# Reordering the first norm, the state-space groups and the attention of a three-part kernel

## The chip, the cores and the metric

The kernel runs on one core of a Trainium2 chip. The metric is the device time of one launch in microseconds (us); lower is better. The kernel before takes 2593.23 us, the median of three runs (2591.46 to 2596.20).

## What is computed

A sequence of 512 tokens of width 1024 goes through two blocks. The first has two layers, each a norm, a wide projection, a gated convolution beside eight retention heads with rotary angles, an output projection and a second norm. The second block puts 16 learned tokens ahead (528 rows) and has a state-space mixer, an MLP, an attention with low-rank queries and keys, and another MLP. What matters for the change, cut from the reference:

```python
# first norm, ahead of the first projection; the angles for cos and sin are made meanwhile
h = x * rsqrt(mean(x * x) + eps) * gain

# state-space mixer: 8 groups of 4 heads, chunks of the sequence
y = y_diag + y_off                       # decays exp(a_cs[l] - a_cs[s]), states carried over chunks
y = y + xs * d_skip                      # skip
g = y * silu(z)                          # gate
g = g * rsqrt(mean(g * g) + EPS)         # norm of one group of 256 channels

# attention: 16 heads, taken in 8 pairs
q = rms_norm(rms_norm(q_lat) @ w_q_b)    # 3 latent tiles of 128, then 96 per head
k = rms_norm([rms_norm(kv_lat) @ w_kv_b, k_pe])
p = softmax(mask(q k^T * scale));  o = p v
```

## The kernel before

**Five programs.** Each engine has a program written out by hand, which it runs in order; semaphores hold an instruction until what it needs is there. So the order of the work on an engine is the order of the calls in its program: sync_program (SP, loads), scalar_program (ScalarE), vector_program (VectorE), pool_program (GpSimd), tensor_program (TensorE, PE).

**Weights.** All weights come as 377 units of 128x1024 f32. SP loads unit u as soon as unit u-2 has been lowered (sync_program, line 350). ScalarE rounds it to its high part (act_split, line 1183; from unit 4 on it waits until PE has used unit u-4), GpSimd subtracts to get the low part, in two halves of 128x512 (pool_low, line 371), and PE multiplies hi by hi, hi by lo and lo by hi (pe_unit, line 396, matmuls on line 405). Activations are split into a high and a low part in the same way, the low part mostly by VectorE. LEAD is 3: a unit is split about three units ahead of its use. A "split" below is one such act_split and the GpSimd work that it releases.

**First norm.** For each of eight tiles m ScalarE makes the square and the high part (act_norm_tile), VectorE the low part (dve_norm_low, the L1737 that PE waits for). PE multiplies tile m of the first two units and adds up the squares (pe_units_behind_norm, line 423; pe_norm_sum, line 417). Between the low parts VectorE makes the rotary angles: dve_angles and dve_turns (range steps for the cosine, then the sine), and dve_reduced (line 1795), three long steps that subtract a multiple of two pi and two that clip. ScalarE splits unit 2 ahead of tile 2 and unit 3 ahead of tile 4. SP loads units 0 and 1, x in four parts, then five small constants, then unit 2 and so on.

**State-space stage.** Eight groups of six units (pe_ssd, act_ssd line 1418, dve_ssd line 2261). Per group VectorE multiplies the decays of each head h (dve_ssd_weights), adds the carried state and the skip (dve_ssd_state_y, dve_ssd_skip), copies the projections out of PSUM (dve_ssd_lift), does the convolutions of the next group (dve_ssd_conv), and then goes through dve_ssd_setup (line 2244): gate products of the group that ends (dve_ssd_gated, L2203), the copy of the next z (dve_ssd_gate, L2089), the sum of the two squares for the group's norm (dve_ssd_squares_sum, L2209), the four products of x and dt (dve_ssd_xdt, L2124), and the state scan (dve_ssd_states). dve_ssd_mean copies the mean of the group before. ScalarE, in order: squares, their high part (L1368), a table load, then per head a split and the decay exponentials (act_ssd_decays, line 1391; the exponential from the chunk's start is L1388, in act_ssd_decays_from_start). PE's mask products (pe_ssd_mask, L706) write the PSUM bank that this exponential reads.

**Attention.** The latents come first (pe_latent, line 895, act_latent, dve_latent), with value tiles (pe_v) between them. Then 8 pairs of heads. A pair's query and key blocks are 0 to 5 (queries) and 6, 7 (keys) of pe_pair_block (line 968); the keys' and queries' squares are summed (pe_pair_totals, L1000), VectorE takes the mean and three Newton steps and scales the keys (dve_pair_keys, L2524). Each pair then has 8 steps i (NS = 8): scores (L1025, L1028), the negative maximum (dve_top, line 2528, its last instruction L2538), the exponential on ScalarE (act_exp, L1592), transposition on PE (L1045), the copy of the turned probabilities out of PSUM on ScalarE (act_copy_pt, line 1612, its copy L1618), and the product with the values. VectorE's dve_pair_out (line 2559, L2562) writes mix_lo, the low part of a pair's output. In the last two pairs PE has no next pair to project and does parts (m, n) of the output projection instead, from FILLERS (line 1086): block m of the output, pair n of the input, listed for each m over all pairs but the last two, then the next-to-last pair.

PE's order at the entry (pe_mla, line 1119), with the steps that the change moves:

```python
pe_latent(g, e)
pe_v(g, e, 1, range(0, 2))
for k in range(8):
    pe_pair_block(g, e, 0, k)
pe_v(g, e, 1, range(2, QT + 1))
for half in range(2):
    pe_pair_totals(g, e, 0, half)
for k in range(6):
    pe_pair_block(g, e, 1, k)
```

Of the kernel before, what the change touches and what calls it, by code (L numbers as in the profile page):

```python
# [98 lines left out]
def rs_qk(pair):  # L99
# [23 lines left out]
    "kpe_part", "kpe", "v2_sum", "v2", "q_proj", "q_squared", "k_raw", "kpe_low", "q2",  # L123
# [226 lines left out]
def sync_program(g, e):  # L350
    S = g.S
    for u in range(UNITS):
        if u >= 2:
            e.wait_ge(S["w_lo"], u - 1)
        e.dma_start(g.w_raw[:, u % 2, :], g.ins["weights"][loaded(u)]).then_inc(S[f"load{u % 2}"], 16)
        if u == 1:
            for i in range(4):
                sync_x(g, e, i)
            for to, name in ((g.ident, "ident"), (g.ident16, "ident16"), (g.mask_t, "mask_t"),
                             (g.mask, "mask"), (g.sel, "sel")):  # L360
                e.dma_start(to[:, :], g.ins[name]).then_inc(S["const"], 16)
# [533 lines left out]
def pe_latent(g, e):  # L895
# [38 lines left out]
    pe_v(g, e, 0, range(1, 3))  # L934
    q_total(2)
    pe_v(g, e, 0, range(3, QT + 1))
# [31 lines left out]
def pe_pair_block(g, e, pair, i):  # L968

    S = g.S  # L970
    u = U_PAIRS[pair]
    if i == 0:
        e.wait_ge(S["lat_lo"], 5)
        e.wait_ge(S["w_lo"], u + 1)
        if pair:
            e.wait_ge(S["q_squared"], pair)
            e.wait_ge(S["q2"], pair)
# [6 lines left out]
    if i == 5:  # L984
        mm.then_inc(S["q_proj"], 1)
    if i == 7:
# [99 lines left out]
FILLERS = [(m, n) for m in range(3) for n in range(PAIRS - 2)] + [(m, PAIRS - 2) for m in range(3)]  # L1086
# [32 lines left out]
def pe_mla(g, e):  # L1119
    pe_latent(g, e)  # L1120
    pe_v(g, e, 1, range(0, 2))
    for k in range(8):
        pe_pair_block(g, e, 0, k)
    pe_v(g, e, 1, range(2, QT + 1))
    for half in range(2):
        pe_pair_totals(g, e, 0, half)
    for k in range(6):
# [263 lines left out]
def act_ssd_decays(g, e, grp, h):  # L1391
# [26 lines left out]
def act_ssd(g, e):  # L1418
# [13 lines left out]
    for grp in range(GROUPS):  # L1432
        e.preload_act_table_set("natural_log_exp_and_others")
        for h in range(HG):
            if h == 0:
                act_split(g, e, U_SSD + GROUP * (grp + 1) + LEAD)
# [120 lines left out]
def act_pair_q_squares(g, e, pair):  # L1557
    S = g.S
    e.wait_ge(S["q_proj"], pair + 1)
    if pair:  # L1560
        e.wait_ge(S["qk_total"], pair)
    e.activation(g.square[:, :, 0:SEQ], g.psum[:, 0:2, :],
# [3 lines left out]
def act_pair_keys(g, e, pair):  # L1566
    S = g.S
    e.wait_ge(S["unit"], U_PAIRS[pair] + 1)
    if pair == 0:
        e.wait_ge(S["kpe_total"], 1)  # L1570
    else:
        e.wait_ge(S["qk_total"], pair)
# [11 lines left out]
def act_exp(g, e, i):  # L1584
# [4 lines left out]
    if i >= 2:  # L1589
# [4 lines left out]
                 accum_out=g.total[:, pair % 2, c:c + 1]).then_inc(S["exp2"], 1)  # L1594

# [39 lines left out]
def act_mla(g, e):  # L1635
    act_latent(g, e)
    act_pair_q_squares(g, e, 0)
    act_pair_keys(g, e, 0)
    act_split(g, e, U_V[1] + LEAD)
    act_v(g, e, 1, range(2, QT + 1))  # L1640
    act_split(g, e, U_PAIRS[1] + LEAD)
    act_pair_rsqrt(g, e, 0)
    act_pair_q_squares(g, e, 1)
    for i in range(ALL_STEPS):
# [8 lines left out]
        if i:  # L1653
# [24 lines left out]
def scalar_program(g, e):  # L1678
# [7 lines left out]
    for m in range(KT):  # L1686
        if m == 2:
            act_split(g, e, 2)
        if m == 4:
            act_split(g, e, 3)  # L1690
        if m % 2 == 0:
            e.wait_ge(S[f"x{m // 2}"], 16)
        act_norm_tile(g, e, 0, m)
    act_tables(g, e)
# [100 lines left out]
def dve_reduced(g, e, n, turn, table):  # L1795
# [3 lines left out]
    e.scalar_tensor_tensor(red, whole[:, :], -TWO_PI[0], g.q[:, :], ALU.mult,  # L1799
                           ALU.add).then_inc(S["reduce"], 1)  # L1800
    e.wait_ge(S["reduce"], s + 4)
    e.scalar_tensor_tensor(red, whole[:, :], -TWO_PI[1], red, ALU.mult,
                           ALU.add).then_inc(S["reduce"], 1)
    e.wait_ge(S["reduce"], s + 5)
    e.scalar_tensor_tensor(red, whole[:, :], -TWO_PI[2], red, ALU.mult,
                           ALU.add).then_inc(S["reduce"], 1)
    e.wait_ge(S["reduce"], s + 6)
    e.tensor_scalar(red, red, 2 * np.pi * turn, PI_BELOW, ALU.add,
                    ALU.min).then_inc(S["reduce"], 1)
    e.wait_ge(S["reduce"], s + 7)  # L1810
    e.tensor_scalar(table[:, :], red, -PI_BELOW, None, ALU.max).then_inc(S["angle"], 1)
# [996 lines left out]
```

## Time and profile before

| What | Value |
|---|---|
| median of three runs | 2593.23 us (2591.46 to 2596.20) |
| the profiled execution | 2591.96 us |
| its span in the trace | 2590.2 us |
| its mean granted clock of TensorE | 0.996 |
| TensorE busy | 2523.6 us, 97% |
| TensorE weight loads | 2179.7 us, 84% |
| VectorE busy | 1165.9 us, 45% |
| ScalarE busy | 993.7 us, 38% |
| GpSimd busy | 1016.0 us, 39% |

The profile is of one execution, recorded by the hardware. PE is TensorE, PEld its weight load (which overlaps), DVE is VectorE, ACT ScalarE, POOL GpSimd, SP SyncE; L405 is line 405 of the kernel. A time in a timeline is counted from the start of the span. "[3.08 <-DVE sb_k L2524]" means that the engine had been idle for 3.08 us before the instruction, and that the last thing it waited for was that instruction of VectorE. Matmuls are pipelined: one is issued every 0.23 us while each is shown for 0.4, so a busy PE is not PE at its peak. The granted clock is shown as a share: 1.00 is 2.4 GHz and 0.50 is 1.2 GHz.

### The profile page before, as it was taken

Reading aid. Unit: us, or ns where it says so; the run is one execution under the profiler, and the core shown is the slowest. Engines: PE = TensorE matmul, PEld = TensorE weight load, DVE = VectorE, ACT = ScalarE, POOL = GpSimd, SP = SyncE. Lnnn points to the kernel's source line nnn. Section 1 sums busy time; section 2 is a strip of 40 time slices with the busy share of each in tenths; the row PEclk is TensorE's granted clock in tenths of the full one; section 3 lists DMA queues with packets and bytes.
Section 4 is the critical chain, followed back from the end, with each engine's and each line's share of the span. In section 5 each row is a group of like instructions: output and inputs, shape, how many; then the busy total and the mean of one; then the engine's idle time right before and its main releaser. Section 6 shows DMA issues by size and latency. Waiting matters only on the chain.

```text
span 2590.2 us, 36665 instructions
## 1 busy us (share of the span) xinstructions
PE 2523.6 (97%) x15184; PEld 2179.7 (84%) x15184; DVE 1165.9 (45%) x1688; ACT 993.7 (38%) x1548; POOL 1016.0 (39%) x759
## 2 busy tenths in 40 slices
PE   7999999999999999899999899999999999999999
PEld 5888888778888887899999899999996776788887
DVE  6454452165445423789899533111234554512211
ACT  4333333343333333444444333222335564523321
POOL 3444444334444443243333245444433010544443
PEclk9999999999999999999999999999999999999999
DMA  4333333223333332122222133232322000333332
GB/s 138 101 101 107 94 105 99 90 78 105 110 95 101 107 90 74 58 66 66 66 60 64 58 90 98 90 90 90 90 69 80 17 25 18 98 98 98 92 96 90
DMA packets 63574, 217.68 MB, mean 84 GB/s; under 512 B 8432, under 2 KB 10864, under 8 KB 63408
## 3 DMA queue, kind: packets, MB, share of 16 engines
q1 hardware_dynamic: 57248, 202.05, 26.0%
q10 hardware_dynamic: 6160, 13.28, 1.6%
q8 instruction: 121, 1.98, 0.3%
q14 instruction: 45, 0.37, 0.0%
HBM read 213.20 MB, written 2.10 MB: 83 GB/s over the span
## 4 chain that ended last, share of the span: by engine, by line
PE 84%; DVE 10%; issue 3%; ACT 2%; DMA 0%; POOL 0%; DVEq 0%; ACTq 0%
PE psum L405 74%; DVE sb_mix_lo L2239 1%; DVE sb_xs L2110 1%; PE psum L503 1%; PE psum L521 1%; PE psum L1060 1%; PE psum L663 1%; DVE sb_top L2536 1%; PE psum L417 1%; PE psum L1026 1%; DVE sb_lift L2082 1%; DVE sb_ct L2110 1%; PE psum L1028 0%; PE psum L1005 0%; DVE sb_rinv L1728 0%
## 5 line engine op out<-in xcount | busy, mean ns | idle before, releaser
L378 POOL TENSOR_TENSOR sb_w_lo<-sb_w_raw,sb_w_hi 128x512 fp32r<-128x512 f32 x754 | 1014.9, 1369 | 1551.3 <-ACT sb_w_hi L1189 1550.8
L405 PE MATMUL psum<-sb_h_hi,sb_w_hi 128*128 128x512 f32 (+1 forms) x2648 | 810.1, 347 | 34.9 <-DVE sb_h_lo L1737 21.7
L405 PE MATMUL psum<-sb_h_lo,sb_w_hi 128*128 128x512 f32 (+1 forms) x2648 | 791.2, 340 | 0.0
L405 PE MATMUL psum<-sb_h_hi,sb_w_lo 128*128 128x512 f32 (+1 forms) x2648 | 788.5, 339 | 0.0
L1189 ACT ACTIVATE sb_w_hi<-sb_w_raw 128x1024 fp32r<-128x1024 f32 x377 | 395.8, 1055 | 492.1 <-PE psum L405 326.3
L405 PEld LDWEIGHTS psum<-sb_h_hi,sb_w_hi 128*128 128x128 f32 x2648 | 456.5, 189 | 104.4 <-issue 25.4
L405 PEld LDWEIGHTS psum<-sb_h_lo,sb_w_hi 128*128 128x128 f32 x2648 | 455.4, 189 | 57.7 <-issue 4.1
L405 PEld LDWEIGHTS psum<-sb_h_hi,sb_w_lo 128*128 128x128 f32 x2648 | 455.2, 189 | 56.0
L405 PE MATMUL psum<-sb_mix_hi,sb_w_hi 128*128 128x264 f32 (+1 forms) x1424 | 414.9, 337 | 14.6 <-DVE sb_mix_lo L2562 3.4
L405 PE MATMUL psum<-sb_mix_lo,sb_w_hi 128*128 128x264 f32 (+1 forms) x1424 | 410.3, 334 | 0.0
L405 PE MATMUL psum<-sb_mix_hi,sb_w_lo 128*128 128x264 f32 (+1 forms) x1424 | 408.9, 333 | 0.0
L405 PEld LDWEIGHTS psum<-sb_mix_hi,sb_w_hi 128*128 128x128 f32 x1424 | 241.9, 188 | 49.4 <-issue 8.6
L405 PEld LDWEIGHTS psum<-sb_mix_hi,sb_w_lo 128*128 128x128 f32 x1424 | 241.6, 189 | 26.9
L405 PEld LDWEIGHTS psum<-sb_mix_lo,sb_w_hi 128*128 128x128 f32 x1424 | 241.7, 188 | 25.2
L2375 DVE TENSOR_TENSOR sb_resid<-sb_resid,psum 128x528 f32<-128x528 f32 (+1 forms) x64 | 44.6, 696 | 289.9 <-PE psum L405 289.9
L2365 DVE SCALAR_TENSOR_TENSOR sb_square<-psum,sb_scale 128x528 f32<-128x528 f32 (+1 forms) x64 | 44.7, 699 | 174.0 <-PE psum L405 173.9
L1483 ACT ACTIVATE sb_scaled<-sb_square 128x528 f32<-128x528 f32 (+1 forms) x64 | 40.8, 638 | 210.7 <-DVE sb_square L2365 210.7
L2369 DVE TENSOR_TENSOR sb_mix_lo<-sb_scaled,sb_mix_hi 128x528 fp32r<-128x528 f32 (+1 forms) x64 | 49.3, 771 | 84.2 <-ACT sb_mix_hi L1485 84.2
L1406 ACT ACTIVATE sb_part<-psum,sb_neg_a 88x88 f32<-88x88 f32 x192 | 46.0, 329 | 97.3 <-PE psum L708 94.1
L2536 DVE TENSOR_REDUCE sb_top<-psum 128x1 f32<-128x528 f32 (+2 forms) x64 | 32.4, 506 | 84.9 <-PE psum L1029 84.8
L1937 DVE TENSOR_TENSOR sb_ssq<-sb_ssq,sb_square 128x512 f32<-128x512 f32 x14 | 10.1, 720 | 129.8 <-ACT sb_square L1285 129.8
L1737 DVE SCALAR_TENSOR_TENSOR sb_h_lo<-sb_resid,sb_cols,sb_h_hi 128x512 fp32r<-128x512 f32 (+1 forms) x48 | 46.1, 961 | 46.7 <-ACT sb_h_hi L1205 46.4
(299 smaller groups left out, 2362.5 us busy)
## 6 DMA issues: line engine op xcount, KB each, us to landing
sb_w_raw<-in_weights SPq DMA_DIRECT2D x377, 512.0 KB, 3.6
sb_decay<-in_decay ACTq DMA_DIRECT2D x16, 640.0 KB, 3.8
sb_resid<-in_x SPq DMA_DIRECT2D x4, 512.0 KB, 9.8
sb_s<-in_decay ACTq DMA_DIRECT2D x16, 128.0 KB, 3.9
out<-sb_resid SPq DMA_DIRECT2D x8, 256.0 KB, 2.1
sb_s<-in_positions ACTq DMA_DIRECT2D x1, 256.0 KB, 9.1
sb_cols<-in_cols ACTq DMA_DIRECT2D x1, 158.5 KB, 4.6
sb_table<-in_rope_table ACTq DMA_DIRECT2D x1, 132.0 KB, 3.4
```

The costliest lines, as they stand in the source:

```text
L378: low = e.tensor_tensor(g.w_lo[:, u % 4, at], g.w_raw[:, u % 2, at], g.w_hi[:, u % 4, at].bitcast(F32), ALU.subtract)
L405: mm = e.matmul(g.psum[0:m, at + b, 0:wd], w[:, slot, P * i:P * i + m], xs[:, tile, c:c + wd], start=first and n == 0, stop=last and n == 2)
L417: mm = e.matmul(g.psum[:, 6 + b, 0:w], g.ones[:, :], g.square[:, m % 2, c:c + w], start=m == 0, stop=m == KT - 1)
L1189: e.activation(g.w_hi[:, u % 4, :], g.w_raw[:, u % 2, :], ACT.Copy).then_inc(S["w_hi"], 1)
L1406: a = e.activation(g.part[0:Q, h % 2, Q * j:Q * j + Q], g.flat(at + Q * j, Q)[0:Q], ACT.Exp, bias=g.neg_a[0:Q, j, n:n + 1])
L1483: e.activation(g.scaled[:, m % 2, c], g.square[:, m % 2, c], ACT.Square).then_inc(S["relu_sq"], 1)
L1737: e.scalar_tensor_tensor(g.h_lo[:, m, c], g.resid[:, m, c], g.gain(n, m), g.h_hi[:, m, c].bitcast(F32), ALU.mult, ALU.subtract).then_inc(S ...
L2110: mm = e.scalar_tensor_tensor(out, g.lift[:, i % 2, 3 - part:3 - part + L], g.col("ssd_conv", 4 * ch + 3 - part), out, ALU.mult, ALU.add)
L2365: e.scalar_tensor_tensor(part(g.square[:, m % 2, c]), product(k), 0.0, part(g.scale[:, c]), ALU.max, ALU.mult).then_inc(S["relu"], 1)
L2369: e.tensor_tensor(g.mix_lo[:, m, c], g.scaled[:, m % 2, c], g.mix_hi[:, m, c].bitcast(F32), ALU.subtract).then_inc(S["hidden"], 1)
L2375: e.tensor_tensor(r, r, product(k), ALU.add).then_inc(S["add"], 1)
L2536: e.tensor_reduce(g.top2[:, n:n + 1], g.flat(at, KEYS[t]), AX_X, ALU.max).then_inc(S["top_raw"], 1)
```

## The change

It reorders work in three stages, and changes no arithmetic but the form of one step.

- **First norm.** SP holds the load of unit 2 until the fourth part of x has landed, and issues the constants behind unit 3. ScalarE splits unit 2 after tile 5 and unit 3 after tile 7. VectorE's dve_reduced is cut in two parts and its parts and dve_turns are spread over tiles 2 to 6.
- **State-space.** The first split of a group goes behind that group's decay exponential from the chunk's start. VectorE's copy of the mean goes into dve_ssd_state_y ahead of its second step. The second skip goes ahead of the lift and convolution of head 3. In dve_ssd_setup the copy of z goes ahead of both gate products, and the sum of squares behind the four products of x and dt.
- **Attention.** The third latent total goes ahead of one value tile. Of the first pair the key blocks go ahead of the query blocks, each query block waits for its own latent tile's low part, and one value tile goes behind the pair's totals; ScalarE's and VectorE's sides follow. The negative maximum becomes a tensor_scalar. The turned probabilities of step 6 are copied by VectorE instead of ScalarE. FILLERS puts (1, 0) ahead of (0, 5). In the last pair dve_pair_out comes at step 6 instead of 7. A semaphore is renamed.

```diff
@@ sync_program
+        if u == 2:
+            e.wait_ge(S["x3"], 16)
         e.dma_start(g.w_raw[:, u % 2, :], g.ins["weights"][loaded(u)]).then_inc(S[f"load{u % 2}"], 16)
         if u == 1:
             for i in range(4):
                 sync_x(g, e, i)
+        if u == 3:
             for to, name in ((g.ident, "ident"), (g.ident16, "ident16"), (g.mask_t, "mask_t"),
...
@@ pe_latent
     q_total(1)
-    pe_v(g, e, 0, range(1, 3))
+    pe_v(g, e, 0, range(1, 2))
     q_total(2)
-    pe_v(g, e, 0, range(3, QT + 1))
+    pe_v(g, e, 0, range(2, QT + 1))
@@ pe_pair_block
+    if pair == 0 and i < 3:
+        e.wait_ge(S["lat_lo"], 3 + i)
+    if i == (0 if pair else 6):
+        e.wait_ge(S["w_lo"], u + 1)
+    if pair == 0 and i == 6:
+        e.wait_ge(S["lat"], 5)
+        e.wait_ge(S["mean"], rs_latent(1))
+        e.wait_ge(S["lat_lo"], 2)
     if i == 0:
-        e.wait_ge(S["lat_lo"], 5)
-        e.wait_ge(S["w_lo"], u + 1)
...
@@ FILLERS
-FILLERS = [(m, n) for m in range(3) for n in range(PAIRS - 2)] + [(m, PAIRS - 2) for m in range(3)]
+FILLERS = [(0, n) for n in range(PAIRS - 3)] + [(1, 0), (0, PAIRS - 3)]
+FILLERS += [(1, n) for n in range(1, PAIRS - 2)] + [(2, n) for n in range(PAIRS - 2)]
+FILLERS += [(m, PAIRS - 2) for m in range(3)]
@@ pe_mla
-    for k in range(8):
+    for k in (6, 7, *range(6)):
         pe_pair_block(g, e, 0, k)
-    pe_v(g, e, 1, range(2, QT + 1))
+    pe_v(g, e, 1, range(2, 4))
     for half in range(2):
         pe_pair_totals(g, e, 0, half)
+    pe_v(g, e, 1, range(4, QT + 1))
@@ act_ssd_decays
     if h == 0:
         act_ssd_decays_from_start(g, e, grp, 0)
+        act_split(g, e, U_SSD + GROUP * (grp + 1) + LEAD)
@@ act_ssd
         for h in range(HG):
-            if h == 0:
-                act_split(g, e, U_SSD + GROUP * (grp + 1) + LEAD)
             act_ssd_decays(g, e, grp, h)
...
@@ act_mla
     act_latent(g, e)
+    act_pair_keys(g, e, 0)
     act_pair_q_squares(g, e, 0)
-    act_pair_keys(g, e, 0)
     act_split(g, e, U_V[1] + LEAD)
-    act_v(g, e, 1, range(2, QT + 1))
+    act_v(g, e, 1, range(2, 4))
+    act_pair_rsqrt(g, e, 0)
+    act_v(g, e, 1, range(4, QT + 1))
     act_split(g, e, U_PAIRS[1] + LEAD)
-    act_pair_rsqrt(g, e, 0)
     act_pair_q_squares(g, e, 1)
...
-        if i:
+        if i and (i - 1) % NS != VECTOR_PT:
             act_copy_pt(g, e, i - 1)
@@ scalar_program
     for m in range(KT):
-        if m == 2:
-            act_split(g, e, 2)
-        if m == 4:
-            act_split(g, e, 3)
         if m % 2 == 0:
             e.wait_ge(S[f"x{m // 2}"], 16)
         act_norm_tile(g, e, 0, m)
+        if m == 5:
+            act_split(g, e, 2)
+    act_split(g, e, 3)
@@ dve_ssd_state_y
     e.tensor_tensor(cdec, cdec, g.flat(4 * 512 + 248 + Q, L - Q), ALU.mult).then_inc(S["state_y"], 1)
+    if grp and c == 0:
+        dve_ssd_mean(g, e, grp - 1, 2)
     e.wait_ge(S["state_y"], n)
@@ dve_ssd_setup
     if grp:
+        dve_ssd_gate(g, e, grp, 0)
         dve_ssd_gated(g, e, grp - 1, 0)
-    if grp:
-        dve_ssd_gate(g, e, grp, 0)
         dve_ssd_gated(g, e, grp - 1, 1)
     dve_ssd_cb(g, e, grp)
+    dve_ssd_xdt(g, e, grp, 0)
+    dve_ssd_xdt(g, e, grp, 1)
     if grp:
         dve_ssd_squares_sum(g, e, grp - 1)
-    dve_ssd_xdt(g, e, grp, 0)
-    dve_ssd_xdt(g, e, grp, 1)
@@ dve_ssd
                 dve_ssd_state_y(g, e, grp, 0)
-                if grp:
-                    dve_ssd_mean(g, e, grp - 1, 2)
...
+            if h == 3:
+                dve_ssd_skip(g, e, grp, 1)
             if not last:
                 dve_ssd_lift(g, e, grp + 1, h)
...
-        dve_ssd_skip(g, e, grp, 1)
@@ dve_top
-    e.scalar_tensor_tensor(g.neg_top[:, n:n + 1], g.top2[:, n:n + 1], -1.0, g.q_scale(pair, h, t),
-                           ALU.mult, ALU.mult).then_inc(S["top"], 1)
+    e.tensor_scalar(g.neg_top[:, n:n + 1], g.top2[:, n:n + 1], g.q_scale(pair, h, t), -1.0,
+                    ALU.mult, ALU.mult).then_inc(S["top"], 1)
+VECTOR_PT = 6
+def dve_copy_pt(g, e, i):
+    S = g.S
+    blocks = min(STEPS[i % NS][1] + 2, QT)
+    e.wait_ge(S["p_turned"], i + 1)
+    act_pt_free(g, e, i)
+    e.tensor_copy(g.p_turned(i % NS, 0, blocks), g.psum[:, 6, 0:P * blocks]).then_inc(S["pt"], 1)
@@ dve_mla
         dve_top(g, e, i)
+        if n == VECTOR_PT + 1:
+            dve_copy_pt(g, e, i - 1)
...
-        if pair and n == 7:
+        if pair and n == (7 if more else 6):
             dve_pair_out(g, e, pair - 1)
@@ vector_program
         if m == 2:
-            dve_reduced(g, e, 0, 0.25, g.cos)
+            dve_reduced(g, e, 0, 0.25, g.cos, range(0, 2))
         if m == 3:
+            dve_reduced(g, e, 0, 0.25, g.cos, range(2, 5))
+        if m == 4:
             dve_turns(g, e, 1, 0.0)
-        if m == 4:
-            dve_reduced(g, e, 1, 0.0, g.sin)
+        if m == 5:
+            dve_reduced(g, e, 1, 0.0, g.sin, range(0, 2))
+        if m == 6:
+            dve_reduced(g, e, 1, 0.0, g.sin, range(2, 5))
```

Left out: the renamed semaphore, the waits of act_pair_q_squares and act_pair_keys that go with the new order of pair 0, and the body of dve_reduced, whose five steps are the same and are now picked by the argument steps.

## Rows read from the trace of the kernel before

**Rows 1.** Page, busy time of each engine: us, share of span, instructions.
```profile
PE 2523.6 (97%) x15184; PEld 2179.7 (84%) x15184; DVE 1165.9 (45%) x1688; ACT 993.7 (38%) x1548; POOL 1016.0 (39%) x759
```

**Rows 2.** Timeline, start: start, duration, engine, line, operation, operands, [idle <-releaser].
```profile
18.24 1.02 PE L417 MATMUL psum<-sb_square,sb_ones 128*128 128x512 f32 x2
...
19.34 1.77 DVE L1799 SCALAR_TENSOR_TENSOR sb_s<-sb_k,sb_q 128x512 f32<-128x512 f32 x1
...
26.10 0.80 PE L405 MATMUL psum<-sb_h_hi,sb_w_hi 128*128 128x512 f32 x1 [4.11 <-DVE sb_h_lo L1737]
...
28.01 0.69 DVE L1799 SCALAR_TENSOR_TENSOR sb_s<-sb_k,sb_q 128x512 f32<-128x512 f32 x1
```

**Rows 3.** Windows: us, busy of PE, PEld, DVE, ACT, POOL, granted clock, DMA.
```profile
26.10:30.00 3.90, 3.90 (x9) 2.80 (x9) 3.73 (x7) 0.00 (x0) 0.00 (x0) 0.50 0.18 75
```

**Rows 4.** PE's waits, 1130 to 1440: what waits, for what: total us, times, longest.
```profile
PE psum L405 <- issue: 2.2, 6, 0.4
PE psum L405 <- DVE sb_zs L2089: 1.8, 6, 0.3
```

**Rows 5.** Timeline, entry to attention.
```profile
1968.45 0.69 DVE L1716 TENSOR_SCALAR sb_mean<-psum 128x512 f32<-128x512 f32 x1 [4.71 <-PE psum L913]
...
1977.06 0.80 PE L405 MATMUL psum<-sb_mix_hi,sb_w_hi 128*128 128x512 f32 x1 [3.08 <-DVE sb_mix_lo L2413]
...
1988.35 0.61 PE L1000 MATMUL psum<-sb_ksq,sb_head_rows 128*128 128x264 f32 x2
...
1996.96 0.51 PE L1028 MATMUL psum<-sb_k,sb_q 128*128 128x144 f32 x2 [1.61 <-DVE sb_k L2524]
```

**Rows 6.** PE's waits, 1995 to 2200, the attention loop.
```profile
PE psum L1025 <- ACT sb_p L1592: 4.6, 7, 0.7
PE psum L1045 <- ACT sb_pt L1618: 4.5, 7, 0.7
...
PE psum L405 <- DVE sb_mix_lo L2562: 3.4, 2, 2.5
```

**Rows 7.** The chain that ended last, 0 to 60: start, duration, what.
```profile
39.11 0.86 PE psum L417 x2
39.97 11.14 PE psum L405 x48
```

**Rows 8.** Timeline, setup of one of seven alike state-space groups.
```profile
1223.34 0.70 DVE L2203 TENSOR_TENSOR sb_y<-sb_y,sb_zs 128x528 f32<-128x528 f32 x1
...
1224.58 1.66 DVE L2203 TENSOR_TENSOR sb_y<-sb_y,sb_zs 128x528 f32<-128x528 f32 x1
...
1227.99 0.64 ACT L1368 ACTIVATE sb_square_r<-sb_square 128x528 fp32r<-128x528 f32 x1 [1.07 <-DVE sb_square L2209]
1228.65 1.28 ACT L1433 ACT_TABLE_LOAD   x1
...
1231.07 0.81 DVE L2124 TENSOR_TENSOR sb_xdte<-psum,sb_dte 88x640 f32<-88x640 f32 x1
...
1233.20 0.52 ACT L1388 ACTIVATE sb_cdec<-psum 128x440 f32<-128x440 f32 x1
...
1234.64 0.28 PE L706 MATMUL psum<-sb_rows,sb_sel 96*88 96x264 bf16 x1
```

**Rows 9.** Windows, VectorE's stretch up to the copy of z; columns as in rows 3.
```profile
1192.12:1224.66 32.54, 31.91 (x293) 30.66 (x292) 31.63 (x42) 16.16 (x35) 9.87 (x7) 1.00 0.17 50
```

**Rows 10.** Timeline, VectorE's small steps beside GpSimd, and ScalarE's copy of probabilities.
```profile
1937.93 3.30 POOL L378 TENSOR_TENSOR sb_w_lo<-sb_w_raw,sb_w_hi 128x512 fp32r<-128x512 f32 x2 [16.86 <-ACT sb_w_hi L1189]
1940.81 0.15 DVE L2401 TENSOR_SCALAR sb_cols<-sb_cols 128x1 f32<-128x1 f32 x1
...
2058.82 0.90 DVE L2538 SCALAR_TENSOR_TENSOR sb_neg_top<-sb_top,sb_rinv 128x1 f32<-128x1 f32 x1
...
2062.76 0.16 DVE L2538 SCALAR_TENSOR_TENSOR sb_neg_top<-sb_top,sb_rinv 128x1 f32<-128x1 f32 x1
...
2066.41 0.59 ACT L1618 ACTIVATE sb_pt<-psum 128x512 f32<-128x512 f32 x1
```

More of the change, by code:

```diff
@@ L122 @@
     "lat", "lat_sq", "lat_total", "lat_scaled", "lat_hi", "lat_lo", "q_gain", "kpe_in", "kpe_sq", "kpe_total",
-    "kpe_part", "kpe", "v2_sum", "v2", "q_proj", "q_squared", "k_raw", "kpe_low", "q2",
+    "kpe_part", "kpe", "v2_sum", "v2", "pair_proj", "q_squared", "k_raw", "kpe_low", "q2",
     "turn", "pad", "v_pad", "qk_total", "k_done", "scores2", "top_raw", "top", "exp2", "p_turned",
@@ L983, in pe_pair_block @@
     mm = pe_unit(g, e, u, 0, (g.mix_hi, g.mix_lo), c0, widths, [PAIR_BLOCKS[i]])
-    if i == 5:
-        mm.then_inc(S["q_proj"], 1)
-    if i == 7:
+    if pair == 0 and i == 5:
+        mm.then_inc(S["unit"], 1)
+    elif i == 5 or pair == 0 and i == 7:
+        mm.then_inc(S["pair_proj"], 1)
+    elif i == 7:
         mm.then_inc(S["unit"], 1)
@@ L1558, in act_pair_q_squares @@
     S = g.S
-    e.wait_ge(S["q_proj"], pair + 1)
     if pair:
+        e.wait_ge(S["pair_proj"], pair + 1)
         e.wait_ge(S["qk_total"], pair)
+    else:
+        e.wait_ge(S["unit"], U_PAIRS[0] + 1)
     e.activation(g.square[:, :, 0:SEQ], g.psum[:, 0:2, :],
@@ L1567, in act_pair_keys @@
     S = g.S
-    e.wait_ge(S["unit"], U_PAIRS[pair] + 1)
     if pair == 0:
+        e.wait_ge(S["pair_proj"], 1)
         e.wait_ge(S["kpe_total"], 1)
     else:
+        e.wait_ge(S["unit"], U_PAIRS[pair] + 1)
         e.wait_ge(S["qk_total"], pair)
@@ L1792, in dve_turns, with dve_reduced @@
     e.wait_ge(S["reduce"], s + 3)
-def dve_reduced(g, e, n, turn, table):
+def dve_reduced(g, e, n, turn, table, steps):
     S = g.S
     s, whole, red = 7 * n, g.k, g.s[:, 0:SEQ]
[L1799 to L1811, printed above, removed]
+    for step in steps:
+        if step:
+            e.wait_ge(S["reduce"], s + 3 + step)
+        if step < 3:
+            e.scalar_tensor_tensor(red, whole[:, :], -TWO_PI[step], red if step else g.q[:, :],
+                                   ALU.mult, ALU.add).then_inc(S["reduce"], 1)
+        elif step == 3:
+            e.tensor_scalar(red, red, 2 * np.pi * turn, PI_BELOW, ALU.add,
+                            ALU.min).then_inc(S["reduce"], 1)
+        else:
+            e.tensor_scalar(table[:, :], red, -PI_BELOW, None, ALU.max).then_inc(S["angle"], 1)
 def dve_tables_done(g, e):
```

## The prediction

> **What bounds the kernel now.** I read the page first: TensorE (PE) is busy 2523.6 of 2590.2 us [rows 1], so no reordering on the other engines can win more than its 66.6 us of idle time, plus what a slow clock stretches. Its matmuls are the same before and after. So the second view is who PE waits for, stage by stage, and the third the timeline around each wait. Four places matter, all touched by the change.
>
> The first is the start, with a stall of 4.11 us on the low part of tile 3, and PE at half its clock behind it (0.50 granted, the 1.2 GHz level, where 1.00 is 2.4 GHz) [rows 2, 3]. The second is the state-space stage: in each of six groups PE waits about 0.37 us on "issue" and 0.30 us on the gate product sb_zs [rows 4]. The third is the entry to attention, with 3.08 us on the query latent and 1.61 us on the first keys [rows 5]. The fourth is the attention loop, with seven waits on the exponentials, seven on the copied probabilities and two on mix_lo, 12.5 us together [rows 6]. The two MLPs and the first block's heads hardly wait.
>
> **The start.** The first two tiles end at 19.26 either way [rows 2]: inputs, splits 0 and 1 and the first vector steps don't move. A tile at full clock is six matmuls at 11.14/48 = 0.232 and one sum of 0.86, so 2.25 us [rows 7]. Six more tiles without a stall end at 32.8; before, the last ended at 39.97 [rows 7]. That is the bound: 7.2 us. What must keep up? Before, ScalarE split unit 2 ahead of tile 2, GpSimd took its low part, and the three long angle steps took 1.77 us each beside GpSimd, against 0.69 alone [rows 2]. Now split 2 comes after tile 5, so the cosine's steps run beside an idle GpSimd and are cut in two and three. Walking the queues in their new order, tiles 2 to 6 have their low parts one to five us before PE wants them. Tile 7 hasn't: the low part of tile 6 and one sine step meet GpSimd's unit 2, and the low part of tile 7 (asked for near 30.0, just when unit 3 reaches GpSimd) ends between 30.8 and 31.8, where PE wants it at 30.5. I take 1.0 us for that: 6.2 us gained, ends 5 and 7.2. At nothing I cost three moves. The new wait for x3 on SP's queue has only the loads of units 2 and 3 and the constants behind it; their splits come ten us later. The constants are first wanted by the transposes behind the 48 matmuls, at 51.1 before [rows 7]. Splits 2 and 3 at about 25 and 30 leave GpSimd done by 33, when PE comes to unit 2. If a load were late, PE would wait there.
>
> **State-space groups.** Three moves help, two cost. VectorE's mean moves ahead of the skip sum, so PE's next unit (which reuses the bank that the mean reads) no longer waits 0.37. The gate product moves ahead of one gating product of 0.70 (0.62 from start to start), while the skip step keeps its share of the way, only earlier [rows 8]. VectorE runs almost without a gap up to that gate (31.63 of 32.54 us [rows 9]), so PE, once freed of the 0.37, would only wait longer at the gate: both together give what VectorE's way shortens, 0.62 per group. Against it: the sum of squares moves from a slot where VectorE idled anyway to behind four products, whose last ends at 1231.88 [rows 8]. ScalarE, in order, waits for that sum before its high part (0.64), the table load (1.28) and the decay exponential (0.52) [rows 8]. With 0.70 for the sum this gives 1231.80 + 0.70 + 0.64 + 1.28 + 0.52 and handovers, 1235.05. PE's mask, which waits for that exponential, was issued at 1234.64 [rows 8]: a new hold of about 0.42. The split behind the decay keeps its ScalarE time out of this hold, but it now reaches GpSimd while VectorE scans the states, and two products there wait for GpSimd; a product of two SBUF tensors took 1.66 beside GpSimd and 0.70 alone [rows 8]. I charge 0.1 per group, an estimate between 0 and the 1.0 that one such product costs more. Six full periods win 0.62 - 0.42 - 0.1 = 0.1 each; the first setup loses 0.42 (VectorE wasn't its limit); the last group keeps the mean's 0.4. Sum: 0.5 us gained, ends -3 and +4.
>
> **Entry to attention.** The query total goes ahead of one value tile (six matmuls, 1.4 us), so the mean starts at 1967.05 instead of 1968.45 and the last query low part is there at about 1975.7 instead of 1977.06 [rows 5]. PE ends its value tiles at 1974.0 as before, then does the two key blocks (12 half-width matmuls, 1.4 us, an estimate from half of 0.232), then the queries from 1975.4, each block behind its low part: the 3.08 is gone, and with it the half clock after it. Six query blocks (4.2 us) and two value tiles (2.8 us) bring the totals to 1982.4 instead of 1988.35 [rows 5]. From totals to the first scores took 8.6 us, mean, root, three Newton steps and two key products [rows 5]; that gives 1991.0. But the next split now falls right behind the root, and GpSimd meets the Newton and key products, two of which should wait about 0.97 each [rows 8]. I take 1992.9, a gain of 4.1 us; ends 3 (a third product caught) and 6.0 (none). PE was free 7.0 us after the totals began; with the one value tile that now stands behind them it is free at 1990.8, so its new wait is 2.1 us.
>
> **Attention loop.** In six pairs one 128x1 step that forms the negative maximum took 0.90 instead of 0.16, with GpSimd at work beside it [rows 10]. It becomes a tensor_scalar whose second operand is a per-partition scalar. The nearest row is a 128x1 tensor_scalar within GpSimd's work: 0.15 [rows 10]. So the exponential and PE's wait come 0.73 earlier, 4.4 us in all; if it still waits, nothing. The Trainium skill (SBUF — State Buffer, "SBUF: two separate sides") has VectorE and GpSimd lock a shared port pair for a whole instruction, also for VectorE's two-port modes, and tensor_scalar is named as such a user in VectorE: DVE Perf Modes, "Mode 2×_2P — use both read ports for one tensor"; by that rule the 4.4 us are not won. The 0.15 row speaks against this for one element, though its operands were constants.
>
> Step 6's probabilities are copied by VectorE, beside ScalarE's step 7 exponential instead of behind it. ScalarE's copy took 0.59 and began as that exponential ended [rows 10]; PE will wait for the exponential's end instead, nearly that much earlier, 0.57, six times: 3.4 us. VectorE's copy (about 0.69, as its own read of 128x512 from PSUM in [rows 5]) can begin while that exponential runs. Behind it queue two key products, the out product and the next maximum; that maximum leaves ScalarE's next copy about 0.2 us before PE wants it. If VectorE's copy slips by more than that, part of the 0.57 returns.
>
> The filler that waited for pair 5's mix_lo (the 2.5 us wait, [rows 6]) trades places with one whose input is old. The moved one waits for the same product behind VectorE's copy, about 0.3: 2.3 gained. The last pair's out product moves one step up, ahead of PE's need: 0.9 gained. Sum of the loop: 4.4 + 3.4 + 2.3 + 0.9 = 11.0, ends 6 and 12.
>
> **How the numbers follow.** 6.2 + 0.5 + 4.1 + 11.0 = 21.8 us. The profiled execution took 2591.96 (span 2590.2), and the median shown, 2593.23, lies 1.3 above it; on the profiled base the forecast is 2570.2, rounded to 2570. Its own range is 2565 to 2576, chance 0.60.
>
> **Rivals.** (1) The tensor_scalar still waits for GpSimd, so that part of the change doesn't do what it says: for it, the step still reads SBUF beside GpSimd, as it did when it took 0.90; against it, the 0.15 row. 4.4 us less, 2574.6, chance 0.12. By the Trainium skill's rule named above it comes out this way. (2) The mask's hold is larger, the sum of squares caught by GpSimd and the state scan late: 1.0 us more in seven groups, 2577. For it: GpSimd is busy 9.87 us of such a stretch of VectorE [rows 9]; against: the low part that it works on then should be done by 1231.5. Chance 0.12. (3) The hold doesn't appear, both SSD waits go (0.9 per group, 5 us), and no key product meets GpSimd (1.9): 2563. Chance 0.12. (4) Slower: the same chain, sum, high part, table load, exponential, mask, becomes the limit of the stage. At 0.42 it costs 2.9 us; the whole gain (21.8) is used up when it holds PE 3.5 us in each of seven groups; with 4.2 us it ends at 2597. The chain's parts add to 3.1 us, and the mask was issued 2.8 us after the last product (1231.88 to 1234.64 [rows 8]), so three collisions of 1 us would have to meet each time. Chance 0.02. The last 0.02 is for no measurable change (gains given back in the MLP that follows).
>
> A measurement here tells 0.2%, about 5 us, from no change. Faster by more 0.95, within 0.03, slower 0.02. The range 2562 to 2580 takes in rivals 1 to 3 and the ends of the unknown costs.
>
> **What the profile will show.** Start: no gap over 1.5 us on PE between 12 and 33 us, clock 1.00 throughout after 17, last tile's sum ending at 33 to 34. State-space: period 49.3 instead of 49.4; a wait of PE's mask on the decay exponential of 0.3 to 0.6; none behind the mean. Entry: first scores at about 11 us before the old place (start, groups and entry together), a wait on keys near 2.1. Loop: no negative maximum over 0.2 us; waits on copied probabilities gone, on exponentials 0.1 to 0.3. Wrong it would be made by 1.0 to 1.8 us steps of VectorE at the named places, or by a mask hold over 1 us.

## The result

The changed kernel takes 2574.51 us, the median of four runs (2572.43 to 2575.05), beside 2593.73 before (now four runs too, 2591.46 to 2596.20): a ratio of 0.9926, 95% interval 0.9913 to 0.9938, so 19.2 us less. The forecast was 2570, its own range 2565 to 2576. Its profiled execution has a span of 2572.8 us at a mean granted clock of 0.995, against 2590.2 before: 17.4 us.

Since TensorE executes nearly the same sequence of matmuls in both kernels, the two traces can be laid side by side: the difference of the starts of the same instruction is the changed kernel's lead at that place, and where the lead grows or shrinks is where time went.

| Place | before, us | after, us | lead, us |
|---|---|---|---|
| end of the first norm's eight tiles | 39.97 | 32.17 | 7.80 |
| setup of the first state-space group | 1079.92 | 1073.72 | 6.20 |
| last state-space group, head 1 | 1444.10 | 1436.38 | 7.71 |
| output projection behind it | 1458.69 | 1452.50 | 6.19 |
| first scores of the attention | 1996.96 | 1986.72 | 10.24 |
| last step of the first pair | 2018.35 | 2010.33 | 8.02 |
| last pair, step 0 | 2158.13 | 2144.33 | 13.80 |
| last pair, behind the fillers | 2166.29 | 2149.78 | 16.51 |
| last pair, last step | 2192.92 | 2175.51 | 17.41 |

The lead grows at the four places that the forecast named, and shrinks at places that it didn't: between the first norm and the state-space stage (1.6), behind the last group (1.5) and in the first pair (2.2, net of 0.5 that the first pair's copy gains).

The start is told by the chain of waits (start, duration, what) and VectorE's timeline of the changed kernel (start, duration, engine, line, operation, operands, count):

```profile
32.17 11.12 PE psum L408 x48
```

```profile
22.61 0.68 DVE L1822 SCALAR_TENSOR_TENSOR sb_s<-sb_k,sb_q 128x512 f32<-128x512 f32 x1
...
26.23 1.76 DVE L1822 SCALAR_TENSOR_TENSOR sb_s<-sb_k,sb_s 128x512 f32<-128x512 f32 x1
```

The first row answers to rows 7: the 48 matmuls behind the tiles begin at 32.17 where they began at 39.97. The angle step that took 1.77 [rows 2] takes 0.68. The one that still takes 1.76 runs beside unit 2's low part (GpSimd, 24.48 to 27.45), and no tile waits more than 0.08.

In the state-space stage (TensorE's waits from 1120 to 1433: total us, times, longest; then a timeline of one group's setup) a new wait stands where rows 4 had two others:

```profile
PE psum L709 <- ACT sb_cdec L1402: 1.9, 7, 0.3
PE psum L408 <- DVE sb_zs L2106: 1.0, 6, 0.2
```

```profile
1225.16 0.69 DVE L2228 TENSOR_TENSOR sb_square<-sb_square 128x528 f32<-128x528 f32 x1
...
1225.88 0.65 ACT L1382 ACTIVATE sb_square_r<-sb_square 128x528 fp32r<-128x528 f32 x1 [4.25 <-DVE sb_square L2228]
...
1226.55 1.28 ACT L1448 ACT_TABLE_LOAD   x1
...
1227.84 0.54 ACT L1402 ACTIVATE sb_cdec<-psum 128x440 f32<-128x440 f32 x1
...
1228.43 0.31 PE L709 MATMUL psum<-sb_rows,sb_sel 96*88 96x264 bf16 x1 [0.26 <-ACT sb_cdec L1402]
```

The "issue" wait of 2.2 us is gone, that on the gate product fell from 1.8 to 1.0, and the mask now waits seven times for the decay exponential. The timeline is the chain of the forecast, link by link: sum, high part, table load, exponential, mask. The table load begins 1.9 us ahead of the mask; in rows 8 it began 6.0 ahead.

At the entry to attention (timeline) and in the loop (TensorE's waits from 1985 to 2190, and all 64 negative maxima as one group: smallest, median and largest duration in ns):

```profile
1982.41 2.99 POOL L381 TENSOR_TENSOR sb_w_lo<-sb_w_raw,sb_w_hi 128x512 fp32r<-128x512 f32 x2 [4.38 <-ACT sb_w_hi L1203]
1982.44 1.82 DVE L2521 SCALAR_TENSOR_TENSOR sb_rinv<-sb_newton,sb_rinv 128x536 f32<-128x536 f32 x1
1984.30 1.65 DVE L2536 TENSOR_TENSOR sb_k<-sb_kpe,sb_rinv 64x528 f32<-64x528 f32 x1
...
1986.72 0.51 PE L1039 MATMUL psum<-sb_k,sb_q 128*128 128x144 f32 x2 [2.35 <-DVE sb_k L2541]
```

```profile
PE psum L1039 <- DVE sb_k L2541: 2.4, 1, 2.4
PE psum L1056 <- ACT sb_p L1608: 1.2, 7, 0.2
PE psum L1036 <- ACT sb_p L1608: 0.8, 1, 0.8
PE psum L408 <- POOL sb_w_lo L381: 0.8, 1, 0.8
PE psum L1039 <- ACT sb_p L1608: 0.4, 1, 0.4
PE psum L1056 <- ACT sb_pt L1637: 0.3, 1, 0.3
```

```profile
L2555 DVE TENSOR_SCALAR sb_neg_top<-sb_top,sb_rinv x64: 211/214/216, 1988.4 to 2173.7; 128x1 f32<-128x1 f32 x64
```

The 3.08 us on the query latent [rows 5] is gone; a Newton step and a key product run beside GpSimd and take 1.82 and 1.65, and TensorE waits 2.35 for the keys. The loop's three waits of 12.5 us [rows 6] have become 1.2 and 0.3, and the 0.8 of the first pair; none on mix_lo is left. The 0.8 on GpSimd stands in both kernels, before at 2205.66, outside the window of rows 6. No negative maximum takes longer than 0.216.

What the forecast didn't price is seen in the windows (us, busy time of PE, PEld, DVE, ACT, POOL with counts, granted clock, DMA share, GB/s), for the 4 us behind a wait of 2.81 in the last state-space group, which both kernels have, first of before, then of after:

```profile
1456.04:1460.04 4.00, 3.87 (x32) 3.87 (x33) 0.80 (x3) 1.56 (x7) 0.00 (x0) 1.00 0.48 137
```

```profile
1448.45:1452.45 4.00, 4.00 (x20) 3.91 (x21) 0.56 (x1) 0.47 (x3) 0.00 (x0) 0.57 0.40 135
...
1986.72:1993.72 7.00, 6.18 (x27) 4.45 (x28) 2.47 (x7) 2.49 (x7) 0.00 (x0) 0.61 0.17 65
```

In the same work TensorE executes 32 matmuls at a clock of 1.00 in the one and 20 at a mean of 0.57 in the other. The last row is the 7 us behind the wait for the keys: 0.61. Whether that belongs to the change is what the first experiments ask.

### The profile page after: what moved, and what is told of

The parts are those of the page before. It is cut to its first block, busy times and chain, and to the rows that moved or that the text cites. A ratio compares the mean times of both kernels' runs of the same rounds, so it can differ in the third digit from the quotient of the medians.

```text
span 2572.8 us, 36661 instructions
## 1 busy us (share of the span) xinstructions
PE 2525.3 (98%) x15184; PEld 2181.8 (85%) x15184; DVE 1168.3 (45%) x1696; ACT 988.9 (38%) x1540; POOL 1013.3 (39%) x759
## 4 chain that ended last, share of the span: by engine, by line
PE 85%; DVE 10%; issue 2%; ACT 2%; POOL 0%; DMA 0%; DVEq 0%; SPq 0%; ACTq 0%
PE psum L408 74%; DVE sb_mix_lo L2258 1%; DVE sb_xs L2127 1%; PE psum L1071 1%; PE psum L506 1%; PE psum L524 1%; PE psum L420 1%; DVE sb_ct L2127 1%; PE psum L1039 1%; PE psum L1037 1%; DVE sb_newton L1745 1%; DVE sb_lift L2099 1%; PE psum L1056 1%; PE psum L1016 0%; DVE sb_xdt L2141 0%
```

## The experiments

### Each stage alone

Three kernels take the kernel before and apply the hunks of one stage only.

```diff
e1_start:     hunks of sync_program, scalar_program, dve_reduced, vector_program
e2_groups:    hunks of act_ssd_decays, act_ssd, dve_ssd_state_y, dve_ssd_setup, dve_ssd
e3_attention: the others
```

> The kernel before with the first norm's edits alone. In the changed kernel the first unit stood 7.8 us earlier at the end of the eight tiles and 7.1 earlier after the second layer's norm, where TensorE's clock was at half behind a stall that both kernels have. Theory: the gain is the start's own and is kept to the end, 7 to 8 us, about 2586 beside 2593.7 before. Rival: the shift itself makes the later stalls fall on a slow clock, which gives back 0.7 to 3 us, 2587 to 2589; then the half clock at the second layer's norm and in the last state-space group shows here too, with nothing of theirs edited.

> The kernel before with the state-space edits alone. Theory: per group 0.62 us gained behind the mean, 0.15 at the gate product, 0.43 lost where the mask waits for the decay exponential: 6 times 0.34 gained, 0.43 lost in the first setup and about 0.6 gained in the last, 2.2 us in all, about 2591.5. The half clock in the last group (1.4 us in the changed kernel) appears here too if these edits cause it, and does not if the 7 us shift from the start does. Rival: the new order of VectorE lengthens something behind the stage, no gain.

> The kernel before with the attention edits alone. Theory: entry 4.1 us gained up to the first scores, 2.2 lost behind them at half the clock that follows the wait of 2.35 us for the keys, 1.0 us gained in each of six pairs, 2.7 at the filler and 0.9 at the last output product: 11.3 to 11.8, about 2582. Rival: without the shift of the earlier stages the clock does not fall behind the 2.35 us wait, as it did not behind the 1.61 us wait of the kernel before: 13.5 to 14, about 2580.

| Run | median, us | beside, before | ratio (95%) | gained |
|---|---|---|---|---|
| e1_start | 2588.30 | 2592.08 | 0.9981 (0.9972 to 0.9990) | 3.8 |
| e2_groups | 2591.28 | 2592.08 | 0.9994 (0.9984 to 1.0003) | 0.8 |
| e3_attention | 2581.24 | 2592.08 | 0.9955 (0.9940 to 0.9970) | 10.8 |

The attention comes out where its expectation was. The start gains less than its theory by the medians, within an interval that runs from 2.6 to 7.3 us; the groups' gain can't be told from none (its trace shows the same 0.62 won behind the mean and 0.43 lost at the mask per group as the changed kernel's, and 1.4 us gained over the stage). The three sum to 15.4 beside 19.2 for the whole, which these intervals allow.

The traces say more. First, the kernel before doesn't start alike in each execution: in e2 and e3, whose start is the old one, the 48 matmuls behind the tiles begin at 37.84 and 38.37, where rows 7 have 39.97. With the new start they begin between 31.95 and 33.53 in nine profiles (mean 32.49, against 38.73 for the three old ones). So the start is worth 6.2 us; the 7.8 of the two profiles compared above is a late execution of the kernel before (1.2) beside an early one of after (0.3).

Second, the clock behind the wait of 2.81 us in the last group. This is the row of the 4 us behind it, first of e1, then e2, then e3:

```profile
1449.99:1453.99 4.00, 4.00 (x33) 4.00 (x34) 0.82 (x2) 1.71 (x7) 0.00 (x0) 1.00 0.47 137
```

```profile
1454.25:1458.25 4.00, 4.00 (x20) 3.91 (x21) 0.56 (x1) 0.36 (x2) 0.00 (x0) 0.57 0.42 135
```

```profile
1454.35:1458.35 4.00, 4.00 (x23) 3.90 (x24) 0.56 (x1) 1.18 (x6) 0.00 (x0) 0.68 0.46 135
```

It falls in e3, where nothing ahead of the attention is edited, and not in e1, which has the shift. So neither the shift nor the group edits cause it: it is one of the things that differ between executions of the same code, and the profile of before happened to be without it. Of the twelve profiles with this wait, two (before and e1) show 1.00 behind it, and ten 0.57 to 0.68. The rival of e1's expectation falls in this form: e1's median does lie in the rival's range, and its profile has the half clock at the second layer's norm, but so have e2 and e3, whose start is the old one.

### The chain ahead of the mask

Two kernels start from the changed one. e4 takes the high part out of the chain, e11 puts the sum back to where it was.

```diff
@@ e4_high_later: act_ssd_setup
         act_ssd_squares(g, e, grp - 1)
-        act_ssd_squares_high(g, e, grp - 1)
@@ act_ssd_decays
         act_ssd_decays_from_start(g, e, grp, 0)
+        if grp:
+            act_ssd_squares_high(g, e, grp - 1)
         act_split(g, e, U_SSD + GROUP * (grp + 1) + LEAD)
@@ e11_sum_back: dve_ssd_setup
+    if grp:
+        dve_ssd_squares_sum(g, e, grp - 1)
     dve_ssd_xdt(g, e, grp, 0)
     dve_ssd_xdt(g, e, grp, 1)
-    if grp:
-        dve_ssd_squares_sum(g, e, grp - 1)
```

> The changed kernel, with the high part of the squares (0.64 us on ScalarE) moved behind the decay exponential and ahead of the split. Theory: the new hold of TensorE's mask is the chain sum, high part, table load, exponential; with the sum and the high part out of it the table load ends before the decay rows come from TensorE, the hold of 0.26 us (0.43 from start to start) goes in all seven setups, 3.0 us, about 2571.5. Rival: the exponential is bound by TensorE's rows or the low part on VectorE comes late for the state scan: the hold stays or moves to the state's copy, 2574.5 or more.

> The changed kernel with the sum of the two squares back ahead of the four products of x and dt. Theory: it isn't free there any more: the squares end at 1221.63, GpSimd lowers a weight from 1221.62 on, so the sum takes up to 1.9 us, the four products end 0.4 to 1.3 us later, and TensorE's state products, which wait for them (0.5 us of slack), are held 0 to 0.8 us, while the mask's hold of 0.26 goes: between 3 us better (2571.5) and 3 us worse (2577.5). Rival: VectorE's idle 2.09 us ahead of the products covers the sum wholly, 2571.5, and moving it was a plain loss of the change.

e4 takes 2570.33 us beside 2592.08 (0.9911, 0.9895 to 0.9928). e11 takes 2575.50 beside 2591.32 (0.9939, 0.9924 to 0.9954). The timelines of the same setup, first e4:

```profile
1220.52 1.28 ACT L1449 ACT_TABLE_LOAD   x1
...
1224.77 0.54 ACT L1401 ACTIVATE sb_cdec<-psum 128x440 f32<-128x440 f32 x1 [2.97 <-issue]
1225.20 0.63 ACT L1382 ACTIVATE sb_square_r<-sb_square 128x528 fp32r<-128x528 f32 x1
...
1226.87 0.28 PE L709 MATMUL psum<-sb_rows,sb_sel 96*88 96x264 bf16 x1
```

then e11:

```profile
1219.12 5.51 POOL L381 TENSOR_TENSOR sb_w_lo<-sb_w_raw,sb_w_hi 128x512 fp32r<-128x512 f32 x4 [9.58 <-ACT sb_w_hi L1203]
...
1221.68 1.80 DVE L2228 TENSOR_TENSOR sb_square<-sb_square 128x528 f32<-128x528 f32 x1 [1.79 <-ACT sb_square L1376]
...
1226.82 2.40 PE L666 MATMUL psum<-sb_xdte,sb_btt 88*128 88x256 f32 x10 [1.00 <-DVE sb_xdte L2141]
```

In e4 the table load begins 4.25 us ahead of the exponential (1.29 in the changed kernel), the exponential comes 0.1 us behind TensorE's decay rows, and the mask (no bracket) doesn't wait; against the changed kernel the lead grows by 0.42 to 0.44 at each of the seven masks, 3.0 us, and hardly elsewhere in the stage. The chain was the cause. In e11 the mask's hold goes too, but the sum lies beside GpSimd and takes 1.80 instead of 0.69, and TensorE's state products wait 1.00 for the four products behind it: from start to start 1.06 lost in each of six groups and 0.43 won in each of seven. The rival of e11 falls: VectorE's idle 1.79 us ahead of the sum doesn't cover it, since the squares come at its end. So moving the sum was right given the other moves, and moving the high part as well is better. By the medians e11 lies only 1.0 us above the changed kernel; its trace loses about 3 in this stage and has the clock at 1.00 behind the wait for the keys, where the changed kernel's profile had 0.61 (below).

### The two edits of the loop

Both start from the changed kernel and take one edit back.

```diff
@@ e6_old_negative: dve_top
-    e.tensor_scalar(g.neg_top[:, n:n + 1], g.top2[:, n:n + 1], g.q_scale(pair, h, t), -1.0,
-                    ALU.mult, ALU.mult)
+    e.scalar_tensor_tensor(g.neg_top[:, n:n + 1], g.top2[:, n:n + 1], -1.0, g.q_scale(pair, h, t),
+                           ALU.mult, ALU.mult)
@@ e7_scalar_copies
-VECTOR_PT = 6
+VECTOR_PT = 8
```

With 8 no step is copied by VectorE.

> The changed kernel with the negative maximum formed by the old scalar_tensor_tensor. Theory: in six pairs it takes 0.90 us again beside GpSimd and the scores wait about 0.65 us more for the exponential: 6 times 0.56 to 0.65, 3.4 to 3.9 us, about 2578. Rival: with step 6's copy off ScalarE the wait is filled by other work and the step costs little, 2575.

> The changed kernel with step 6's copy of the turned probabilities back on ScalarE. Theory: TensorE waits 0.69 us for it again instead of 0.17 for the exponential: 6 times 0.47 to 0.52, about 3 us, 2577.5; the two waits are of different steps, so this is the same with the new negative maximum as it was with the old. Rival: the waits of one pair cover each other and only one of the two edits carries the loop's gain of 1.03 us per pair: 2574.5 here, or 2580.

e6 takes 2576.68 us beside 2593.44 (0.9934, 0.9919 to 0.9949), e7 2576.05 (0.9931, 0.9916 to 0.9946). The first row is of e6, the second of e7, both TensorE's waits from 1985 to 2190:

```profile
PE psum L1036 <- ACT sb_p L1608: 4.7, 7, 0.8
```

```profile
PE psum L1056 <- ACT sb_pt L1637: 5.5, 8, 0.8
```

Each edit taken back brings back its own wait and not the other's. Laid beside the changed kernel, e6 loses 0.64 to 0.66 at each of six scores, but wins 0.17 back at the next transposition, whose wait of 0.17 for the exponential is then covered: 0.48 net, 2.9 us. e7 loses 0.57 to 0.59 at each of seven transpositions, 0.55 net. 0.48 and 0.55 are the 1.03 per pair that the changed kernel gains. The medians (2.2 and 1.5 above the changed kernel's) are lower than these sums and than the expectations; they stand beside another set of runs, and both profiles had a higher mean clock (0.997) than the changed kernel's (0.995): behind the wait for the keys it was 0.76 in e6 and 1.00 in e7, for 0.61.

### The split at the entry

```diff
@@ e5_split_later: act_mla
-    act_split(g, e, U_PAIRS[1] + LEAD)
     act_pair_q_squares(g, e, 1)
+    act_split(g, e, U_PAIRS[1] + LEAD)
```

> The changed kernel, with the split at the entry to attention (unit U_PAIRS[1] + LEAD) moved behind the next pair's squares on ScalarE, so that GpSimd starts about 3 us later. Theory: the third Newton step (1.83 us) and the first key product (1.65) were long because GpSimd worked beside them; alone they take 0.72 and 0.70, the wait of 2.35 us for the keys falls to about 0.3, and TensorE's clock doesn't fall behind it: 2 us from the wait and up to 2 from the clock, 2571 to 2572.5. Rival 1: GpSimd then meets later key products and maxima and the loop's first waits grow by as much, 2574.5. Rival 2: the clock falls all the same, 2572.5.

2569.86 us beside 2593.44 (0.9908, 0.9891 to 0.9924). The timeline of the same three steps:

```profile
1983.31 0.72 DVE L2521 SCALAR_TENSOR_TENSOR sb_rinv<-sb_newton,sb_rinv 128x536 f32<-128x536 f32 x1
1984.06 0.70 DVE L2536 TENSOR_TENSOR sb_k<-sb_kpe,sb_rinv 64x528 f32<-64x528 f32 x1
...
1985.53 0.51 PE L1039 MATMUL psum<-sb_k,sb_q 128*128 128x144 f32 x2 [0.29 <-DVE sb_k L2541]
```

1.82 and 1.65 have become 0.72 and 0.70, and the wait 0.29: 2.06 us from start to start, shown to be GpSimd's presence. Nothing is given back in the loop. Behind it the clock stayed at 1.00, which is worth another 2.6 us against the changed kernel's profile; but that part isn't the wait's alone. This row is of e7, which has the wait of 2.36 us unchanged, for the 7 us behind it:

```profile
1986.96:1993.96 7.00, 6.19 (x41) 4.96 (x41) 4.23 (x9) 3.42 (x10) 0.00 (x0) 1.00 0.17 66
```

In seven profiles with this wait the clock behind it was below 1.00 in four (0.60 to 0.76) and 1.00 in three. The three with 1.00 gain the same 2.6 on the changed kernel's profile there. So what the first pair lost in the profile of after is a slow clock that some executions have and some have not.

### The places of the first splits

```diff
@@ e8_old_splits: scalar_program
     for m in range(KT):
+        if m == 2:
+            act_split(g, e, 2)
+        if m == 4:
+            act_split(g, e, 3)
...
-        if m == 5:
-            act_split(g, e, 2)
-    act_split(g, e, 3)
```

> The changed kernel with the splits of units 2 and 3 back ahead of tiles 2 and 4; the angle steps stay cut and spread. Theory: GpSimd's presence beside the angle steps made the stall of 4.11 us, so with the early splits the eight tiles end 2 to 5 us later than 32.2, at 34 to 37, and the time is about 2577 to 2579. Rival: cutting and spreading the steps is enough by itself, since no tile's low part has more than three steps ahead of it: the tiles end at 32 to 33, 2574.5.

2577.10 us beside 2593.44 (0.9937, 0.9922 to 0.9952). The timeline of its start:

```profile
17.54 1.06 ACT L1203 ACTIVATE sb_w_hi<-sb_w_raw 128x1024 fp32r<-128x1024 f32 x1 [5.67 <-DMA sb_w_raw<-in_weights]
...
20.55 0.50 PE L408 MATMUL psum<-sb_h_hi,sb_w_hi 128*128 128x512 f32 x1 [1.45 <-DVE sb_h_lo L1757]
...
25.59 0.50 PE L408 MATMUL psum<-sb_h_hi,sb_w_hi 128*128 128x512 f32 x1 [2.51 <-DVE sb_h_lo L1757]
```

The angle steps take 1.77 and 1.64 again, tiles 2 and 3 wait 1.45 and 2.51, and the tiles end at 37.11, 4.6 us behind the mean of the new start. The rival, that cutting the steps is enough, falls: of the start's 6.2 us, about three quarters hang on the place of the splits. That all of it is GpSimd beside the angle steps isn't shown. The first row is ScalarE, which stands 5.67 us in front of tile 2's high part until unit 2 has landed (4.48 in the kernel before): e8 keeps the changed kernel's SP order, which issues that load at 13.76 instead of 8.80. Tile 2's wait is of this kind; tile 3's low part came behind the two long angle steps. The median lies only 2.6 us above the changed kernel's, as expected; the trace loses 5.1 up to the entry and wins 2.6 behind the keys, where the clock stayed at 1.00.

### Together, and one wait more

e9 has the edits of e4 and e5. e10 has these and moves one more call.

```diff
@@ e10_and_low: dve_ssd
             if h == 1:
...
+                if last:
+                    dve_ssd_low(g, e, grp - 1)
                 dve_ssd_weights(g, e, grp, 2)
...
-            if h == 2 and last:
-                dve_ssd_low(g, e, grp - 1)
```

> The changed kernel with both earlier moves: the high part of the squares behind the decay exponential, and the entry's split behind the next pair's squares. Theory: the two gains lie in different stages and add: 3.0 from the groups and 2.06 from the wait for the keys, and up to 2 more where the clock fell behind that wait, 2567 to 2569. Rival: the gain of the one is lost to a slow clock in the other's stage, 2570 as with either alone.

> As the run with both moves, and in the last state-space group VectorE makes the low part of the group before ahead of the weights of head 2, not behind head 2's carried state. TensorE waited 2.81 us for that low part in every profile, and in most of them ran at half clock behind it, 1.1 to 1.4 us more. Theory: the wait is VectorE's order alone, it goes, and with it the half clock there: 2.8 to 4.2 us less than the run with both moves, 2563 to 2565.5. Rival: the weights of head 2 come later by the low part's 1.4 us and TensorE waits for them instead: no gain.

e9 takes 2566.43 us beside 2591.32 (0.9903, 0.9886 to 0.9919), e10 2561.73 (0.9885, 0.9871 to 0.9900). The gains add: by place 3.0 at the masks and 2.06 at the keys, as each alone, and by the medians 8.1 below the changed kernel's 2574.51, with the slow clock behind the keys gone in the profile too. e10's profile has no wait on that low part. TensorE's waits from 1420 to 1460, the first row from e9, and then all that is left in e10:

```profile
PE psum L408 <- DVE sb_mix_lo L2259: 2.8, 1, 2.8
...
PE psum L408 <- issue: 1.8, 2, 1.0
```

Its lead over e9 grows there by the wait (2.98 from start to start) and by the half clock behind it (1.4). The medians differ by 4.7, more than the 4.2 expected at most; e9's profile has one more half clock, at 1474, which costs it 1.5 beside e10's. e10 beats both kernels: 29.6 us below the kernel before, where the change gave 19.2.

## Why the prediction was right, and where its terms were off

The sign, the mechanisms and the range hold: 2574.5 lies in the forecast's own range, 4.5 above its value. By its own steps:

- **Start, 6.2 forecast.** 6.2 measured as the mean of profiles, with the tiles' end at 32.5 for a forecast of 33 to 34. Rows 7 alone overstated the old time by 1.2, and the allowance of 1.0 for tile 7 (0.08 us of waiting found) was not needed; the two errors cancelled, which is luck. Nor do the first two tiles end at 19.26 either way: they end at 18.28 in the changed profile and between 18.08 and 19.66 in all thirteen, so 32.8 was no bound. Of the three old angle steps one took 1.77 and two 1.64. That the splits' place carries most of it, e8 shows.
- **Groups, 0.5 forecast.** 1.5 found, the lead going from 6.20 at the first setup to 7.71 in the last group. The hold of the mask came as worked out, 0.43 for 0.42, seven times. The 0.62 behind the mean came too, and in the last group in full, where 0.4 was charged. The term left out is the gate product, which gave 0.15 more in each of six groups. The charge of 0.1 held in size: two scan products took 1.40 and 0.94 beside GpSimd (0.42 alone), and 0.1 goes in small steps, 0.06 of it at the products with the carried state. So a full period won 0.23 and not 0.1, 49.13 us from mask to mask (1179.30 to 1228.43) and not 49.3.
- **Entry, 4.1 forecast.** The lead grows from 6.19 to 10.24, 4.05. Two steps caught by GpSimd, as forecast, and the wait 2.35 for 2.1.
- **Loop, 11.0 forecast.** 9.9 found: 9.4 from 8.02 to 17.41, and 0.5 for the first pair's copy, which lies ahead of 8.02. The failing term is the negative maximum: 0.73 per pair was charged, the whole shortening of the step (the new form takes 0.21 alone, too, where the old took 0.16), while TensorE's wait for it was only 0.66 [rows 6] and 0.17 comes back as the next wait. e6 shows 0.48, 2.9 us in six pairs for 4.4. The copy gave 0.55 for 0.57, the filler 2.7 for 2.3 (its own terms, 2.5 less 0.3, make 2.2), the last product 0.9.
- **What no step had.** A slow clock behind waits that the change doesn't touch or newly makes: in this pair of profiles it cost some 5.7 us (1.6 between the first norm and the groups, 1.5 in the last group, 2.6 in the first pair), because the one execution of before had less of it at these places. It is larger than the 4.5 us between forecast and result: against it stand the start's 1.6 of early and late executions and the 1.0 more from the groups, with it the 1.1 less from the loop. The sum was made against one profile as if its clock were the kernel's.

Of the rivals, (1) falls, though the result, 2574.5, stands at its number, 2574.6: that is chance. All 64 negative maxima took 0.211 to 0.216, seven of them wholly within GpSimd's work. By the Trainium skill (SBUF — State Buffer, "SBUF: two separate sides"), as the prediction took it, the shared port pair would have held them; for a tensor_scalar of one element per partition the trace shows no hold, so here the measurement decides. For operations that read two SBUF tensors the trace agrees with the Trainium skill there: 1.65 to 1.82 us beside GpSimd against 0.70 to 0.72 without it. (2) falls, the hold staying at 0.43. (3) is nearly the kernel that e9 is: without the hold and the two caught steps it takes 2566.4, not 2563 (its 0.9 per group is more than the 0.67 of rows 4). (4) didn't come near its point.

**Open.** How much of the start's 6.2 us is kept to the end: e1's medians give 3.8 with an interval of 2.6 to 7.3, its profile's span 6.1 (2584.1 for 2590.2). What decides in which execution the clock falls behind a wait of 2.4 or 2.8 us; the same code showed both. And some edits weren't run by themselves: the hold of unit 2's load, the cut of the angle steps, the moves of mean, gate and skip, the new order at the entry, the filler and the last product. For these the traces alone speak.

## What to carry to other kernels

Walk the new order of a moved step on every engine that it passes: the mask's hold of 0.43 us was read off the old trace by adding a chain of four links in their new order, and its cure, to let only what the next engine needs stand ahead of the table load, followed from the same chain. Where VectorE's operations on two SBUF tensors meet GpSimd's, move the meeting to where nobody waits (the start's splits, the entry's split) before making the work smaller. Price a wait that you create or keep twice, once for its length and once for a slow clock behind it, and take a stage's old time from several profiles, not from one.

## What was unexpected of the hardware

The same wait, 2.35 us for the keys, was followed by a granted clock of 1.00 in three profiles and of 0.60 to 0.76 over the next 7 us in four; the wait of 2.81 us in the last group by 1.00 in two and 0.57 to 0.68 over the next 4 us in ten. A table load of 1.28 us was followed by the exponential that needed it within 0.01 us (1226.55 plus 1.28, then 1227.84). A tensor_scalar of 128x1 took 0.211 to 0.216 us wherever it fell, seven times wholly within GpSimd's subtraction, where the scalar_tensor_tensor that it replaced had taken 0.90 to 1.24.
